# Hybrid convolution and attention layers: where three convolution taps are computed, two key tables, and the order of the last latent queries

## What was changed

Three parts. (1) The taps of the short convolution leave TensorE: ScalarE writes the first tap (a copy with a scale per channel), VectorE adds the second and third, and then multiplies by `gb`, which it reads from PSUM. (2) The `rk` tables get two sets of buffers, in the storage of `xblk[0]`; the loads of the first two wait until the block that lay there is stored; the two small tables load only the 32 partitions that are used; other buffers move. (3) The latent queries of the last block (2304) become steps, one per attention unit from unit 12 on; ScalarE goes into the attention without waiting for them.

```diff
+LAST_Q = 12
 # TensorE, short convolution
-                    b = bk.take(("gb", ci, bi), cact, ("gb", ci, bi))
+                    b = bk.take(("gb", ci, bi), yaw, (ci, bi))
...
-                    if bi == 0:
-                        pe.wait_ge(*dgs.at(("sc", ci)))
-                    pe.wait_ge(*pw.at((ci, min(bi + 1, last))))
-                    b = bk.take(("sc", ci, bi), yaw, (ci, bi))
-                    for u in bk.free:
-                        pe.wait_ge(*u[0].at(u[1]))
-                    p0 = PADS3[bi] - 1
-                    for j in range(3):
-                        i = pe.matmul(ps[b][:, :n], dg[:, 3 * ci + j, :], ppad[:, p0 + j:p0 + j + n], start=(j == 0), stop=(j == 2))
-                    i.then_inc(*scm.inc((ci, bi)))
 # ScalarE, short convolution
-                    act.wait_ge(*cin.at(("gb", ci, bi)))
-                    act.activation(tmpf[2 + bi % 2][:, :n], ps[bk.of[("gb", ci, bi)]][:, :n], AF.Copy).then_inc(*cact.inc(("gb", ci, bi)))
+                    act.wait_ge(*pw.at((ci, bi)))
+                    act.activation(tmpf[2 + bi % 2][:, :n], ppad[:, p0:p0 + n], AF.Copy, scale=cv("scw", ci)).then_inc(*cact.inc(("t0", ci, bi)))
 # VectorE, short convolution (the 12 diagonal matrices are no longer made)
-                    dve.wait_ge(*scm.at((ci, bi)))
-                    dve.wait_ge(*cact.at(("gb", ci, bi)))
-                    dve.tensor_tensor(cat0[:, ci, gt:gt + n], ps[bk.of[("sc", ci, bi)]][:, :n], tmpf[2 + bi % 2][:, :n],
-                                      ALU.mult).then_inc(*yaw.inc((ci, bi)))
+                    t = tmpf[2 + bi % 2][:, :n]
+                    dve.wait_ge(*cact.at(("t0", ci, bi)))
+                    dve.wait_ge(*pw.at((ci, min(bi + 1, last))))
+                    for j in (1, 2):
+                        if j == 2:
+                            dve.wait_ge(*scm.at((ci, bi, 1)))
+                        p0 = PADS3[bi] - 1 + j
+                        dve.scalar_tensor_tensor(t, ppad[:, p0:p0 + n], cv("scw", j * 4 + ci), t, ALU.mult, ALU.add
+                                                 ).then_inc(*scm.inc((ci, bi, j)))
+                    dve.wait_ge(*scm.at((ci, bi, 2)))
+                    dve.wait_ge(*cin.at(("gb", ci, bi)))
+                    dve.tensor_tensor(cat0[:, ci, gt:gt + n], ps[bk.of[("gb", ci, bi)]][:, :n], t, ALU.mult).then_inc(*yaw.inc((ci, bi)))
 # SyncE, key tables
         def rope_k(gt):
-            if gt == 0:
-                sp.wait_ge(*dnm.at((0, 0, 1536)))
+            i = LAT_NO[gt]
+            if i < 2:
+                sp.wait_ge(*nt.at((jobs[last_pp - 2][0], 7)))
+                sp.wait_ge(*x_st[0].at(jobs[last_pp - 2][0]))
             else:
-                before = LAT_BLOCKS[LAT_NO[gt] - 1][0]
+                before = LAT_BLOCKS[i - 2][0]
...
-            for j, src in enumerate((C64_d, S64_d, C32_d, S32_d)):
-                sp.dma_start(out=rk[j][:], in_=src[:, gt:gt + 512]).then_inc(*rk_ld.inc(gt, 16))
+            for j, src in enumerate((C64_d, S64_d)):
+                sp.dma_start(out=rk[i % 2][j][:], in_=src[:, gt:gt + 512]).then_inc(*rk_ld[i % 2].inc((gt, j), 16))
+            for j, src in enumerate((C32_d, S32_d)):
+                sp.dma_start(out=rk[i % 2][2 + j][64:96, :], in_=src[64:96, gt:gt + 512]).then_inc(*rk_ld[i % 2].inc(gt, 16))
...
         store(last_pp - 2)
         rope_k(0)
         rope_k(512)
+        rope_k(1024)
         store(last_pp - 1)
-        rope_k(1024)
         rope_out(2048, 256)
+        rope_k(1536)
 # latent queries of the last block, on TensorE (ScalarE and VectorE alike)
+            ring = bq if bi < len(ATT_BLOCKS) - 1 else bp
...
-        latent_queries(len(ATT_BLOCKS) - 1)
+        lq = latent_queries(len(ATT_BLOCKS) - 1)
         for u in range(len(UNITS) + 2):
             if u < len(UNITS):
                 scores(u)
             if u >= 2:
                 values(u - 2)
+            if LAST_Q <= u:
+                next(lq, None)
 # ScalarE, ahead of the attention
-        act.wait_ge(*qd.at("all"))
+        act.wait_ge(*qd.at(("rp", 1024, 1)))
+        act.wait_ge(*qp.at(("r", 1024, 1)))
 # VectorE: these waits move from ahead of the attention to the first unit that needs them
+            if u == min(PREP):
+                dve.wait_ge(*vm1.at("VM"))
+                dve.wait_ge(*krow.at("rope"))
```

More of the change, by code:

```diff
@@ L305, in build_pass @@
     QG = [sb("QG%d" % i, [128, 4, 1280], BF16, at=o + i * 10240) for i in range(2)]
-    rk = [sb("rk%d" % j, [128, 512], F32, at=o + j * 2048) for j in range(4)]
     vout = sb("vout", [128, 4, 128], F32, at=o + 8192)
@@ L335, in build_pass @@
     o = X0
[L336 to L342, removed]
+    rk = [[sb("rk%d%d" % (i, j), [128, 512], F32, at=o + (4 * i + j) * 2048) for j in range(4)] for i in range(2)]
+    qaf = sb("qaf", [128, 3, 512], F32, at=o)
+    qab = [sb("qab%d" % i, [128, 3, 512], BF16, at=o + 6144 + i * 3072) for i in range(2)]
+    rpf = [sb("rpf%d" % i, [128, 512], F32, at=o + 12288 + i * 2048) for i in range(2)]
+    VM = [sb("VM%d" % i, [128, 22, 192], BF16, at=o + i * 22528) for i in range(2)]
+    o = X0 + 16384
+    rq = [[sb("rq%d%d" % (i, j), [128, 512], F32, at=o + (4 * i + j) * 2048) for j in range(4)] for i in range(2)]
+    pT = [sb("pT%d" % i, [128, 2, 512], BF16, at=o + i * 2048 if i < 3 else NSW0 + 12800) for i in range(4)]
     def cat1(kc, grp, lt, n):
@@ L418, in build_pass @@
     pw = sig("conv3_in_written")
-    scm = sig("conv3_summed")
+    scm = sig("conv3_taps")
     yaw = sig("conv3_gated")
@@ L435, in build_pass @@
     cst_ld = sig("cache_loaded")
-    rk_ld = sig("k_rope_loaded")
+    rk_ld = [sig("k_rope_loaded%d" % i) for i in range(2)]
     km = sig("k_projected")
@@ L830, in latent_queries @@
                 pe.wait_ge(*qb_ld.at("all"))
+            ring = bq if bi < len(ATT_BLOCKS) - 1 else bp
             for p in range(4):
-                b = bq.take(("qn", gt, p), *((qac, ("qn", gt, p)) if p < 2 else (qd, ("qn", gt, p))))
-                for u in bq.free:
+                b = ring.take(("qn", gt, p), *((qac, ("qn", gt, p)) if p < 2 else (qd, ("qn", gt, p))))
+                for u in ring.free:
                     pe.wait_ge(*u[0].at(u[1]))
@@ L838, in latent_queries @@
                 i.then_inc(*q2.inc(("qn", gt, p)))
+                yield
             for c in range(2):
-                b = bq.take(("qr", gt, c), qac, ("qr", gt, c))
-                for u in bq.free:
+                b = ring.take(("qr", gt, c), qac, ("qr", gt, c))
+                for u in ring.free:
                     pe.wait_ge(*u[0].at(u[1]))
@@ L880, in pe_prog @@
             if bi:
-                latent_queries(bi - 1)
+                for _ in latent_queries(bi - 1):
+                    pass
             pe.wait_ge(*qac.at(("sqa", gt, 2)))
@@ L1167, in act_prog @@
                     n = CONV_BLOCKS[bi][3]
+                    p0 = PADS3[bi] - 1
                     if 6 * ci + bi >= 2:
                         act.wait_ge(*yaw.at((ci, bi - 2) if bi >= 2 else (ci - 1, bi + 4)))
-                    act.wait_ge(*cin.at(("gb", ci, bi)))
-                    act.activation(tmpf[2 + bi % 2][:, :n], ps[bk.of[("gb", ci, bi)]][:, :n], AF.Copy).then_inc(*cact.inc(("gb", ci, bi)))
+                    act.wait_ge(*pw.at((ci, bi)))
+                    act.activation(tmpf[2 + bi % 2][:, :n], ppad[:, p0:p0 + n], AF.Copy, scale=cv("scw", ci)).then_inc(*cact.inc(("t0", ci, bi)))
                 side.tick()
@@ L1240, in act_prog @@
                 act.wait_ge(*kd.at(("cn", 2304, 1)))
+                act.wait_ge(*kp.at(("r", 1536)))
                 act.wait_ge(*km.at(("v", 2304)))
@@ L1490, in dve_prog @@
                 taps(ci + 2)
-            elif ci == 2:
-                for j in range(12):
-                    dve.tensor_scalar(dg[:, j, :], ident_b[:], cv("scw", j % 3 * 4 + j // 3), None, ALU.mult).then_inc(*dgs.inc(("sc", j // 3)))
         side.drain()
@@ L1527, in dve_prog @@
             if ci:
-                dve.wait_ge(*scm.at((ci - 1, last)))
+                dve.wait_ge(*scm.at((ci - 1, last, 2)))
             for k in range(last + 3):
@@ L1563, in dve_prog @@
                 dve.stream_shuffle(tmpf[1][:, :n], tmpf[0][:, :n], SWAP16).then_inc(*kd.inc(("ksh", gt)))
-                dve.wait_ge(*rk_ld.at(gt))
+                dve.wait_ge(*rk_ld[LAT_NO[gt] % 2].at(gt))
                 dve.wait_ge(*kd.at(("rsh", gt)))
-                dve.tensor_tensor(tmpf[3][64:96, :n], tmpf[3][64:96, :n], rk[3][64:96, :n], ALU.mult).then_inc(*kd.inc(("rb", gt)))
+                dve.tensor_tensor(tmpf[3][64:96, :n], tmpf[3][64:96, :n], rk[LAT_NO[gt] % 2][3][64:96, :n], ALU.mult).then_inc(*kd.inc(("rb", gt)))
                 dve.wait_ge(*kd.at(("ksh", gt)))
-                dve.tensor_tensor(tmpf[1][:, :n], tmpf[1][:, :n], rk[1][:, :n], ALU.mult).then_inc(*kd.inc(("kb", gt)))
```

(36 more changed lines are left out.)

## What the kernel has to compute

```python
def _conv_mixers(h, ...):                      # layer 0
    u = h @ w_in
    ya = gate_b * _depthwise_conv(gate_c * xa, sc_w)            # 3 taps per channel, 512 channels
    z = ub[..., :512] * sigmoid(ub[..., 512:])                  # 31 taps, then LayerNorm and SiLU
    z = silu(_layernorm(_depthwise_conv(z, cf_dw_w) + cf_dw_b, ...))
    return concatenate([ya, z]) @ w_out + b_out

def _attn_project(h, ..., pos):                # layer 1
    q  = _rmsnorm(q heads);  k = _rmsnorm(k heads);  v
    mq = _rmsnorm(u[..., o3:o4], q_a_norm) @ w_q_b              # latent queries, 8 heads of 64 + 32
    ckv, kr = _rmsnorm(compressed keys and values), rotary key
    if pos is not None:                        # latent tokens alone
        q, k, mq[..., 64:], kr = _rope_2d(each, pos)
# then attention: 8 heads over k and v, and 8 latent heads over the expansion of ckv
```

## The kernel as it stood

| what | before |
|---|---|
| time, median of 3 runs | 2702.85 us (2684.16 to 2703.13) |
| profiled execution, its own time | 2706.18 us |
| its span on the slowest core (core 1) | 2704.5 us |
| spans of all cores | 2677.8 to 2704.5 us |
| TensorE busy | 2489.3 us (92%) |
| VectorE busy | 1233.7 us (46%) |
| ScalarE busy | 1370.2 us (51%) |
| GpSimd busy | 178.5 us (7%) |
| chain that ended last | PE 80%, DVE 8%, issue 3%, ACT 3%, DMA 3%, POOL 1% |

### One profiled run, no edit

One profiled execution on the slowest core, in us unless ns is written; L12 is line 12 of the kernel. 1 busy time (PEld: TensorE's weight loads), 2 busy tenths in 40 slices (PEclk: granted clock), 3 DMA queues, 4 the chain that ended last, 5 costly groups with the idle time before them and its releaser, 6 DMA issues.

```text
span 2704.5 us, 40086 instructions; the slowest of 8 cores (2677.8 to 2704.5 us)
## 1 busy us (share of the span) xinstructions
PE 2489.3 (92%) x13496; PEld 1237.0 (46%) x13496; DVE 1233.7 (46%) x1900; ACT 1370.2 (51%) x1898; POOL 178.5 (7%) x257
## 2 busy tenths in 40 slices
PE   3899998899999999868789999999989999999995
PEld 1365554545555555334333333333344555555552
DVE  2566445544103520467855566666545441034204
ACT  3710555454114621546679999999935551133112
POOL 1000000011000000322210000000000000000100
PEclk8899998999999999868989999999977899999998
DMA  8463013689343643661100000001044453446532
GB/s 189 125 119 61 13 27 85 174 183 188 59 77 78 149 84 65 154 150 39 43 15 1 1 1 1 1 1 24 10 117 133 96 142 81 70 89 156 95 54 109
DMA packets 60899, 220.38 MB, mean 81 GB/s; under 512 B 6176, under 2 KB 27008, under 8 KB 55584
## 3 DMA queue, kind: packets, MB, share of 16 engines
q0 software_dynamic: 29072, 112.44, 25.2%
q1 hardware_dynamic: 31632, 105.37, 11.6%
HBM read 283.46 MB, written 43.06 MB: 121 GB/s over the span
## 4 chain that ended last, share of the span: by engine, by line
PE 80%; DVE 8%; issue 3%; ACT 3%; DMA 3%; POOL 1%; SPq 0%; DVEq 0%; ACTq 0%; POOLq 0%
PE psum L632 27%; PE psum L656 13%; PE psum L913 10%; PE psum L931 9%; PE psum L701 4%; PE psum L606 4%; PE psum L741 3%; PE psum L549 2%; DVE ntmp L1316 2%; PE psum L686 2%; DVE ntmp L1682 2%; DVE xblk L1319 2%; PE psum L856 1%; PE psum L751 1%; DMA awb<-ada_w 1%
## 5 line engine op out<-in xcount | busy, mean ns | idle before, releaser
L632 PE MATMUL psum<-HB,wgu 128*128 128x512 bf16 (+1 forms) x4224 | 781.5, 347 | 0.0
L632 PEld LDWEIGHTS psum<-HB,wgu 128*128 128x128 bf16 x4224 | 414.8, 99 | 356.2 <-issue 29.9
L1290 ACT ACTIVATE pT<-psum 128x1024 bf16<-128x1024 f32 (+1 forms) x608 | 560.2, 999 | 32.6 <-PE psum L913 27.4
L1404 DVE TENSOR_TENSOR actb<-psum,tmpf 128x512 bf16<-128x512 f32 (+1 forms) x264 | 158.6, 602 | 682.1 <-PE psum L632 612.0
L1078 ACT ACTIVATE tmpf<-psum 128x512 f32<-128x512 f32 (+1 forms) x264 | 138.0, 523 | 426.6 <-PE psum L632 426.3
L1682 DVE RECIPROCAL ntmp<-psum 64x512 f32<-64x512 f32 x80 | 268.4, 3355 | 159.5 <-PE psum L931 158.8
L656 PE MATMUL psum<-actb,wdb 128*128 128x512 bf16 (+1 forms) x1452 | 264.9, 345 | 0.0
L1087 ACT ACTIVATE HB<-psum 128x512 bf16<-128x512 f32 (+1 forms) x96 | 50.4, 525 | 309.2 <-PE psum L656 309.2
L1316 DVE SCALAR_TENSOR_TENSOR ntmp<-HB,Gcoef,nrs 128x512 f32<-128x512 bf16 (+1 forms) x168 | 110.8, 660 | 192.3 <-ACT nrs L1000 167.3
L656 PEld LDWEIGHTS psum<-actb,wdb 128*128 128x128 bf16 x1452 | 142.5, 98 | 120.8 <-issue 5.7
L913 PE MATMUL psum<-QG,KG 128*128 128x512 bf16 (+1 forms) x608 | 177.7, 374 | 4.9 <-ACT pT L1290 3.9
(11 more groups left out here) (215 smaller groups left out, 2564.9 us busy)
## 6 DMA issues: line engine op xcount, KB each, us to landing
wgu<-wgu POOLq DMA_DIRECT2D x88, 512.0 KB, 5.5
x_scr<-xblk SPq DMA_DIRECT2D x12, 2048.0 KB, 9.1
xblk<-x_scr SPq DMA_DIRECT2D x12, 2048.0 KB, 11.0
wdb<-wdn POOLq DMA_DIRECT2D x24, 704.0 KB, 7.8
xblk<-x SPq DMA_DIRECT2D x8, 2048.0 KB, 8.3
awb<-ada_w POOLq DMA_DIRECT2D x24, 512.0 KB, 7.6
awbx<-ada_w POOLq DMA_DIRECT2D x24, 512.0 KB, 10.7
x_scr<-xblk SPq DMA_DIRECT2D x6, 1024.0 KB, 12.3
```

The costliest lines, as they stand in the source:

```text
L632: i = pe.matmul(ps[b][:, :n], wgu[s][:, kc, half * 128:(half + 1) * 128], HB[gi][:, kc, lt:lt + n], start=(kc == 0), stop=(kc == 7))
L1290: act.activation(pT[u % 4][:, :, :n], psum[:, b:b + 2, :n], AF.Exp, scale=0.125 if HEADS[j][0] == "g" else 96.0 ** -0.5).then_inc(*pe_x.in ...
L1404: dve.tensor_tensor(actb[:, hc, lt:lt + n], ps[bk.of[("u", l, hc, gt)]][:, :n], tmpf[t_i % 4][:, :n], ALU.mult).then_inc(*hid.inc((l, hc, ...
```

## Expected

The prediction took TensorE to bound the short convolution, and the first key load and the wait behind the row copies to be on the path later. Gains of 10, 0 and 9 us sum to 19: 2684 us, range 2666 to 2702.

## Timing with the edit

Faster: a run takes 1.1% less time than it did.

The changed kernel takes 2659.52 us (median of 20 runs, 2656.61 to 2941.03), the one before 2700.65 us in the same comparison (20 runs). The ratio is 0.9893, 95% interval 0.9864 to 0.9922: 1.07% less, 29 us (21 to 37). They take 2676.6 us in the kernel before and 2652.2 us in the changed one, 24.4 us less. The profile before has mean clocks of 0.950 to 0.967, and in it cores 0 and 1 took 15 and 19 us longer than the others behind the attention; so it looks 47 us longer than the one after.

What follows compares the result with a forecast made beforehand.

Steps and rivals of the forecast that it cites:

- the convolution: Short convolution: TensorE is the bound, so removing its tap matmuls takes 13 us off the path; counted as 10 us gained.
- the key tables: Key tables: first load waits for a block's store, then moves fewer bytes; counted 0, between 5 us lost and 5 gained.
- the attention's start: Start of the attention: first exponential about 12 us earlier without the wait behind the row copies, 3 back; counted 9 us.
- the 3 us taken back: Short convolution: VectorE nearly full, about 26 of 29 us, with the LayerNorm in its order; 13 us becomes 10.
- the wait behind the row copies: Start of the attention: it holds the first exponential until the copies land; without it ScalarE begins about 12 us earlier.
- 3 us that the prediction gave back inside the attention: Attention: last latent queries take ScalarE's time and one PSUM bank for six groups may stall TensorE a little; 3 us lost.

## Afterwards

### Why the prediction was right in direction and too small in size

The forecast was 2684 us with a range of 2666 to 2702, 19 us less than 2702.85, as the sum of three terms: 10 from the convolution, 0 from the key tables, 9 from the attention's start. The measured median of 2659.52 us lies below that range; the ratio of 0.9893, put on the starting value of 2702.85 us, gives 2674 us, inside it. The direction was right; the gain was 29 us (21 to 37) by the ratio, and 24.4 us (2676.6 to 2652.2) on undisturbed cores, those of all executions with a mean granted clock of at least 0.966. The prediction gave 0.66 to a change within 1% and 0.30 to a larger gain; the measured 1.07% lies just past that line, with its interval (0.78 to 1.36%) on both sides of it.

The main cause of the outcome is two separate gains of equal size, less one loss. The convolution's tap matmuls left TensorE, which bounds that stage: 13.0 us, and with this part alone the kernel had a ratio of 0.9935. The last latent queries went into the attention: undoing that part alone cost 13.1 us on undisturbed cores. The key tables gave back 4.6 us: their stage is 100.9 us in the changed kernel and 96.3 us in the kernel with the taps alone, and adding the second part to the taps cost the undisturbed cores 4.5 us (2660.8 to 2665.3). The profile before, with 99.2 us for that stage, is a poor measure for this, since its granted clock there was 0.72 to 0.74 on six of the eight cores, against 0.82 to 0.87 with the taps alone. The forecast came near the total because its errors partly cancelled: it counted 3 us too little for the first gain, 4 too little for the second, and nothing for the loss of 4.6.

**The convolution: mechanism right, the 3 us taken back wrong.** The prediction took 13 us of tap matmuls off the path and then 3 back, since VectorE would be nearly full. VectorE was 24.2 us busy in a stretch of 28 us, near the forecast (26 of 29), but TensorE was busy 28.00 of the 28: the stage shortened by all of the 13.0 us, on every core (125.5 to between 112.3 and 112.5). VectorE's passes took 748 ns each, 9% more than the 685 ns of the pass it was likened to, and that cost nothing either; the kernel before has passes of the same form (L1316, 748 ns), which would have given the right price. The prediction gave no sum for its 13 us, only a busy time by shape of 13.0 and 3.7 us and that neighbours overlap; that the figure came out to the tenth is luck. The trace has the sum. These are two groups of eight matmuls in the short convolution before, core 1, of 512 and of 256 columns (chain: start us, us, what):

```profile
284.19 1.73 PE psum L751 x8
...
302.37 0.87 PE psum L751 x8
```

That is 216 and 109 ns for one, so the 48 long and 24 short tap matmuls are 13.0 us. The Trainium skill's page "TensorE: Matmul & The Clock Gate", section "Wait — 56ns, not 53.3ns?", gives 215.7 ns between matmuls of 512 columns at full clock; an estimate by it, 48 of those and 24 of 256 columns at 109 ns, is 13.0 us. The trace agrees, with its 216 ns. For a stage that TensorE fills, the term is the time from one matmul's start to the next, times their count; the busy time by shape counts the stretches in which neighbours overlap twice.

**The key tables: the failed step.** The prediction said that the first load held VectorE back before, and counted 0 for its new wait and its fewer bytes together, between 5 us lost and 5 gained. The loss of 4.6 us lies just inside, but the reading behind the 0 was wrong. The chain, the work that ended last followed back from the end, showed 16.8 us of that transfer, and the prediction took the path to run through it; VectorE had waited 0 to 1.8 us for it on the eight cores, so there was next to nothing to gain and all of a later landing to lose. In the changed kernel VectorE waited 2.1 to 9.9 us, because the load is issued only after a block of x has been stored, on core 3 19.6 us into the stage instead of 12.0. With that one set of tables put where it lay before, VectorE waited for none, and the key stage took 94.3 us. GpSimd, which multiplies with the same tables, had waited for them 7.0 to 10.5 us before and still waited 0 to 6.5 us with that set put back, but VectorE did not wait for GpSimd there in either kernel. That the rest of the second part gains about 2 us (94.3 against 96.3 us) is the trace's word from one execution.

**The attention's start: size nearly right, cause misnamed.** The prediction said that the exponentials started late because of the wait behind the row copies (the DMA copies of the rotary rows of the block before), and that 12 us would come from dropping it, 3 of them lost again in the attention. It counted 9 us; the third part was worth 13.1 us. On core 3 before, the 13.8 us between ScalarE's last work for the query norms and its first exponential were 7.9 us of waiting for TensorE to project the last latent queries, 3.6 us of copying them out with gaps between, and 2.3 us of the named wait. Here are ScalarE's waits in that stretch of the kernel before, and of the changed kernel, in which the two long ones are gone (the 6.0 is the same in both and lies ahead of it):

```profile
ACT HB L1226 <- PE psum L836: 7.9, 1, 7.9
ACT sqb L1268 <- DVE qab L1667: 6.0, 1, 6.0
ACT rpf L1233 <- PE psum L844: 2.3, 3, 1.1
ACT pT L1290 <- DVE epsc L1671: 2.3, 1, 2.3
```

```profile
ACT sqb L1275 <- DVE qab L1688: 6.0, 1, 6.0
ACT rpf L1238 <- PE psum L840: 1.1, 1, 1.1
```

TensorE could project those queries only after VectorE had scaled their input (`qab`), and VectorE came to that after the rotary work of the block before (`rpb`). On core 3 before, VectorE and then TensorE:

```profile
1350.86 0.69 DVE L1629 TENSOR_TENSOR rpb<-rpf,nrs 128x512 bf16<-128x512 f32 x1 [1.29 <-POOL rpf L1741]
1351.47 1.27 DVE L1667 SCALAR_TENSOR_TENSOR qab<-qaf,colv,rs 128x256 bf16<-128x256 f32 x3
```

```profile
1352.99 2.72 PE L836 MATMUL psum<-qab,wqb_s 128*128 128x256 bf16 x12 [8.28 <-DVE qab L1667]
```

Taking the wait away alone, with the queries left ahead, gained 5.2 us of query stage and attention together in the profiles (734.95 to 729.75 us) and 3.1 us on undisturbed cores (2665.3 to 2662.2); moving the queries gained another 8.9 (to 720.85) and 10.0 (to 2652.2). By either measure most of the gain came with the queries and not with the wait. The chain ended in the row copies only because they came last of several waits in a row.

The 3 us that the prediction gave back inside the attention were right. From the first exponential to the last it takes 588.2 us with the queries ahead and no wait, and 591.5 us with the queries inside: 3.3 us, with the granted clock at 1.00 over the first 32 us in both. ScalarE's timeline on core 2 shows them between the exponentials (start us, us, what):

```profile
1329.96 12.15 ACT L1299 ACTIVATE pT<-psum 128x1024 bf16<-128x1024 f32 x13
1342.00 0.77 ACT L1228 ACTIVATE HB<-psum 64x256 bf16<-64x256 f32 x2
1342.79 1.02 ACT L1299 ACTIVATE pT<-psum 128x1024 bf16<-128x1024 f32 x1
1343.71 0.77 ACT L1228 ACTIVATE HB<-psum 64x256 bf16<-64x256 f32 x2
1344.51 2.16 ACT L1299 ACTIVATE pT<-psum 128x1024 bf16<-128x1024 f32 x2
1347.26 1.02 ACT L1299 ACTIVATE pT<-psum 128x1024 bf16<-128x1024 f32 x1 [0.59 <-PE psum L910]
1348.44 0.38 ACT L1238 ACTIVATE rpf<-psum 128x256 f32<-128x256 f32 x1 [0.16 <-PE psum L840]
```

**What stays open.** With the taps alone, undisturbed cores were 15.8 us shorter, 2.8 more than the changed stage explains. It is not the 12 diagonal matrices that VectorE no longer makes ahead of the stage: the short convolution starts 273.5 us into the span before and 272.3 to 274.1 us without them (medians of eight cores). The stages behind it have the same code, and in the profile before they differ from core to core (the feed-forward part of layer 0 from 621.9 to 626.5 us). Whether the change has a part in that was not settled. Nor was it tested what decides how much of the lower clock falls behind the first exponential.

### What to carry to other kernels

Where TensorE is busy all of a stage, work moved from it to an engine with room can be worth its matmuls' whole time from start to start; here it was, with that engine then busy for nearly nine tenths. A transfer that stands in the chain is not yet a wait: look at what its reader waited for, and before a buffer is laid on storage that frees late, look at when the first load can then be issued. At a stage boundary several waits lie one behind the other; the one that ended last is a part of the gap, and only a run that takes it away alone tells how large a part.

### What the runs showed of the hardware

A short stall at the start of a stage can cost more than itself, but need not. With a wait of 2.6 us ahead of the first exponential the granted clock over the next 12 us was 0.72 on six cores and 0.86 on two, without the wait 1.00 on all eight, and query stage and attention together differed by 5.2 us. In the kernel before and in the one with the taps alone, which have the same wait, most cores had 0.86 there, two had 1.00, and the attention took about 3 us longer than without it.

The first key tables took 16.8 us to land before (core 1) and 17.3 us after (core 0), though the set is smaller after (two tables of 256 KB and two quarter ones instead of four of 256 KB). The median over all loads of such a table before was 5.3 to 6.0 us; in the stretch of the first load the 16 DMA engines were busy all the time or nearly so (share 1.01 from 1139 to 1156 us on core 1 before, 0.95 from 1131 to 1148 us on core 0 after). Both the issue and the bytes show in the landing, the issue more: on core 3 the smaller set, issued 11.5 us into the key stage, landed at 24.9 us, where the larger one, issued at 12.0 us, had landed at 27.4; issued at 19.6 us, the smaller set landed at 38.1.
